# Branch-weight sums made in the last attention block, last weights loaded in the output stage, next input's sums ahead of theirs

**Trace summary.** The page is one execution under the profiler, slowest core; times in us unless marked ns, Lnnn a source line. Parts: engine busy times, 40 slices in busy tenths (PEclk is TensorE's granted clock), DMA queues, the critical chain, the costliest instruction groups (busy, mean ns, idle before and its releaser), DMA issues. The chain is left out here.

```text
span 4579.0 us, 62058 instructions
## 1 busy us (share of the span) xinstructions
PE 4237.6 (93%) x22261; PEld 2581.2 (56%) x22261; DVE 2649.2 (58%) x6147; ACT 1410.3 (31%) x2889; POOL 732.6 (16%) x750
## 2 busy tenths in 40 slices
PE   7899999999986999979889999999978989997998
PEld 5656656565642333335455454545447868776765
DVE  4544444434344333336468999999966655546665
ACT  1233333333320111113357301010147767660000
POOL 0011010110103555532142000000012121000000
PEclk9899999999987999989999999999989999998999
DMA  9765555556415878746463544544463242122331
GB/s 288 233 196 159 181 165 180 166 160 178 144 66 200 324 237 295 250 146 210 150 189 102 174 112 116 149 113 118 135 185 84 66 109 71 46 91 86 110 121 60
DMA packets 661913, 705.33 MB, mean 154 GB/s; under 512 B 195929, under 2 KB 514609, under 8 KB 648689
## 3 DMA queue, kind: packets, MB, share of 16 engines
q1 hardware_dynamic: 570192, 495.68, 36.2%
q0 software_dynamic: 63696, 185.05, 11.9%
q10 hardware_dynamic: 27728, 20.71, 1.4%
HBM read 770.36 MB, written 135.36 MB: 198 GB/s over the span
## 5 line engine op out<-in xcount | busy, mean ns | idle before, releaser
L2004 PE MATMUL l_unit<-l_xT,l_w 128*128 128x512 f32 x2048 | 912.9, 595 | 32.5 <-DMA l_xT<-mid_xn3T 28.8
L2004 PEld LDWEIGHTS l_unit<-l_xT,l_w 128*128 128x128 f32 x2048 | 388.6, 191 | 471.2 <-issue 458.6
L2105 DVE TENSOR_SCALAR_CACHE_REDUCE l_work<-l_score,l_trial 128x384 bf16<-128x384 f32 (+1 forms) x434 | 617.3, 1476 | 8.9
L430 PE MATMUL f_ring<-f_win,f_hT 128*128 128x512 f32 x1024 | 467.9, 614 | 16.5 <-issue 10.5
L1370 PE MATMUL e_ph<-e_gateup,e_rowsT 128*64 128x512 f32 x1536 | 343.8, 600 | 6.2 <-DVE e_rowsT L1537 5.0
L430 PEld LDWEIGHTS f_ring<-f_win,f_hT 128*128 128x128 f32 x1024 | 196.8, 196 | 259.3 <-issue 247.3
L2446 DVE CUSTOM_DVE_ANT_0 sparse_scores<-sparse_s,sparse_pen 128x512 f32<-128x512 f32 (+3 forms) x320 | 182.8, 609 | 183.5 <-PE sparse_s L126 166.2
L538 PE MATMUL f_ring<-f_wout,f_trio 128*128 128x512 f32 x512 | 226.6, 601 | 1.4 <-DVE f_trio L921 1.4
L1370 PEld LDWEIGHTS e_ph<-e_gateup,e_rowsT 128*64 128x64 f32 x1536 | 108.6, 138 | 205.5 <-issue 200.2
L1551 DVE TENSOR_TENSOR e_act<-e_ph,e_sig 128x256 f32<-128x256 f32 x48 | 20.4, 425 | 343.2 <-ACT e_sig L1417 343.2
L1680 PE MATMUL b_pp<-entry_w,b_xT 128*128 128x424 f32 (+1 forms) x512 | 208.3, 561 | 2.3 <-DVE b_xT L1782 2.3
(11 more groups left out here) (425 smaller groups left out, 7210.1 us busy)
## 6 DMA issues: line engine op xcount, KB each, us to landing
f_win<-in_w_in SPq DMA_DIRECT2D x64, 2048.0 KB, 8.1
l_w<-in_w_in SPq DMA_DIRECT2D x144, 512.0 KB
f_win<-in_w_in SPq DMA_DIRECT2D x128, 256.0 KB, 5.0
mid_ys<-e_out SPq DMA_DIRECT2D x48, 512.0 KB
f_wout<-in_w_ada SPq DMA_DIRECT2D x20, 1024.0 KB, 12.0
f_win<-in_w_in SPq DMA_DIRECT2D x16, 1024.0 KB, 6.9
mid_gzT<-l_out SPq DMA_DIRECT2D x64, 256.0 KB
o_gates<-mid_gzT SPq DMA_DIRECT2D x16, 1024.0 KB, 9.0
```

What stands on the lines that cost most here:

```text
L430: mm = nc.tensor.matmul(to[:, :], hT[:, k, :], w[:, k, :], start=(k == 0), stop=(k == KD - 1))
L2004: mm = nc.tensor.matmul(pu[n % 2][:, :], w[:, n % WB, k, :], xT[:, t % 2, k, :], start=(k == 0), stop=(k == KD - 1))
L2105: V.tensor_scalar(unread, score(b), at_least(b), None, op, ALU.add, accum_out=count[:, b:b + 1])
```

**Timings so far.**

| what | value |
|---|---|
| time, median of 3 runs | 4576.23 us (4575.94 to 4577.98) |
| profiled execution: its own time, and its span | 4580.85 us, 4579.0 us |
| output stage in the profile | 4129.8 to 4579.0 us |
| last TensorE matmul of the sparse attention / last VectorE result there | ends 4125.8 / ends 4126.5 us |
| VectorE idle in the last attention block, before its steps at 4105.19 and 4115.02 | 6.39 us and 3.46 us |
| sums of one branch's weights (`a_sums`, four operations) | 4129.86 to 4134.84 us |
| sums of one branch input (`b_sums`, four operations of 0.43 us) | 4134.93 to 4136.69 us |
| sums of the last weights (four operations of 2.29 us) | 4169.08 to 4178.30 us |
| granted TensorE clock, 4120 to 4130 / 4130 to 4140 / 4140 to 4150 us | 0.90 / 0.59 / 1.00 |
| granted TensorE clock, 4170 to 4180 / 4180 to 4190 / 4190 to 4200 us | 0.50 / 0.70 / 1.00 |
| DMA, 4130 to 4140 us | 313 GB/s |
| TensorE busy, 4180 to 4280 us | 98.2% |

**Task.**

```python
gate_a = sigmoid(za + b_merge[0]);  gate_b = sigmoid(zb + b_merge[1])
merged = gate_a * (ya @ w_branch_a) + gate_b * (yb @ w_branch_b)
h = h + merged @ w_out
return rms_norm(h, final_norm_gain)
```

**Modification.** The sums of both branches' weights move from the head of `stage_output` into the sparse attention's last block, after the row maxima of its steps p = 1 and p = 2, and the sums of the first branch-a input behind that block's last result. That input is loaded with the branch weights; the last weights (4 MB) are loaded at the head of `stage_output` instead, behind the first b input, the b gates and the a gates. The sums of input a1 (`sums_y(0, 1)`) go ahead of the sums of the last weights. `a_sums`, `b_sums` and `branch_halves` move out of the stage, and their tiles are allocated ahead of the sparse attention; their operations are unchanged.

```diff
@@ stage_attend, SyncE, after the last block's loads
-                    sp.dma_start(g.w_last[:], g.w_out_2[0].rearrange(...)).then_inc(g.w_out_loaded, 16)
+                    sp.dma_start(g.branch_in[:, 0, :, :], g.yaT.rearrange(...)[:, :, 0:2 * P]).then_inc(g.w_out_loaded, 16)
@@ stage_attend, VectorE, loop over steps (i, p)
                         for m in range(2):
                             rowmax(ni, 2 * np_ + m)
+                    if not banded and i == NB - 1 and p in (1, 2):
+                        if p == 1:
+                            v.wait_ge(g.w_out_loaded, 48)
+                        a_sums(v, V, branch_halves(g, p - 1)).then_inc(g.first_sums, 1)
+                        v.drain()
                     if p == PAIRS - 1:
                         inverse_sums(i)
...
                         gated(n)
+                if not banded:
+                    b_sums(v, V, branch_halves(g, 0)).then_inc(g.first_sums, 1)
+                    v.drain()
@@ stage_output, SyncE
+                    if n or i:
-                    sp.dma_start(y[:, n, :, :], ...).then_inc(y_loaded[n], 16)
+                        sp.dma_start(y[:, n, :, :], ...).then_inc(y_loaded[n], 16)
...
+                load_branch(1, 0)
                 load_branch(0, 0)
-                load_branch(1, 0)
+                sp.dma_start(wo[:], g.w_out_2[0].rearrange(...)).then_inc(last_loaded, 16)
                 load_x(0)
@@ stage_output, TensorE
                 pe.wait_ge(g.w_out_loaded, 48)
+                pe.wait_ge(g.first_sums, 3)
...
-                        if p == "P1":
-                            pe.wait_ge(y_loaded[n], 16 * (i + 1))
-                        if p == "P6":
-                            pe.wait_ge(y_sums, 2 * i + n + 1)
-                            if i == 0:
-                                pe.wait_ge(branch_sums, n + 1)
+                        if p == "P1" and n + i:
+                            pe.wait_ge(y_loaded[n], 16 * (i + n))
+                        if p == "P6" and n + i:
+                            pe.wait_ge(y_sums, 2 * i + n)
                     else:
                         if p == "P1":
                             pe.wait_ge(merged, i + 1)
+                            if i == 0:
+                                pe.wait_ge(last_loaded, 16)
@@ stage_output, VectorE
-                v.wait_ge(g.w_out_loaded, 48)
-                a_sums(v, V, branch_halves(0)).then_inc(branch_sums, 1)
-                v.drain()
-                sums_y(0, 0)
                 sums_y(1, 0)
-                a_sums(v, V, branch_halves(1)).then_inc(branch_sums, 1)
-                v.drain()
                 branch_a(0)
                 branch_b(0)
+                sums_y(0, 1)
+                v.wait_ge(last_loaded, 16)
                 b_sums(v, V, last_halves(0)).then_inc(last_sums, 1)
                 v.drain()
-                sums_y(0, 1)
                 v.wait_ge(w_loaded, 16)
```

More of the change, by code:

```diff
@@ L2135, in _, with branch_halves, a_sums, b_sums @@
                     V.scalar_tensor_tensor(out=row, in0=row, scalar=floor[:, b:b + 1], in1=rank[:, 0:n], op0=ALU.is_lt, op1=ALU.max).then_inc(marked, 1)
+def branch_halves(g, n):
+    lo, hi = slice(0, 2), slice(2, 4)
+    left, right = slice(0, 512), slice(512, D)
+    w, s = g.w_branches[:, n, :, :], g.branch_sums[:, n, :, :, :]
+    b, t = g.branch_in[:, n, :, :], g.branch_in_sums[:, n, :, :, :]
+    return dict(A11=w[:, lo, left], A12=w[:, hi, left], A22=w[:, hi, right], S3=w[:, lo, right], S1=s[:, 0, :, :], S2=s[:, 1, :, :], S4=s[:, 2, :, :],
+                B11=b[:, lo, 0:P], B21=b[:, hi, 0:P], B22=b[:, hi, P:2 * P], T3=b[:, lo, P:2 * P], T1=t[:, 0, :, :], T2=t[:, 1, :, :], T4=t[:, 2, :, :])
+def a_sums(eng, of, h):
+    of.tensor_tensor(h["S1"], h["S3"], h["A22"], ALU.add)
+    eng.drain()
+    of.tensor_tensor(h["S2"], h["S1"], h["A11"], ALU.subtract)
+    of.tensor_tensor(h["S3"], h["A11"], h["S3"], ALU.subtract)
+    eng.drain()
+    return of.tensor_tensor(h["S4"], h["A12"], h["S2"], ALU.subtract)
+def b_sums(eng, of, h):
+    of.tensor_tensor(h["T1"], h["T3"], h["B11"], ALU.subtract)
+    eng.drain()
+    of.tensor_tensor(h["T2"], h["B22"], h["T1"], ALU.subtract)
+    of.tensor_tensor(h["T3"], h["B22"], h["T3"], ALU.subtract)
+    eng.drain()
+    return of.tensor_tensor(h["T4"], h["B21"], h["T2"], ALU.subtract)
 def stage_attend(nc, g, banded):
@@ L2275, in _ @@
                         sp.dma_start(g.w_branches[:, n, :, :], w[0].rearrange("(k p) n -> p k n", p=P)).then_inc(g.w_out_loaded, 16)
-                    sp.dma_start(g.w_last[:], g.w_out_2[0].rearrange("(k p) n -> p k n", p=P)).then_inc(g.w_out_loaded, 16)
+                    sp.dma_start(g.branch_in[:, 0, :, :], g.yaT.rearrange("(k p) t -> p k t", p=P)[:, :, 0:2 * P]).then_inc(g.w_out_loaded, 16)
             @block.gpsimd
@@ L2515, in stage_output @@
         sem = x.enter_context(semaphores(nc, "output"))
-        wab, wo = g.w_branches, g.w_last
+        wo = sb("w_last", [P, KD, D])
         fg = sb("o_gain", [P, D])
-        ws = sb("o_branch_sums", [P, 2, 3, 2, 512])
         wt = sb("o_last_sums", [P, 3, 4, 512])
-        y = sb("o_y", [P, 2, 4, W])
-        yt = sb("o_y_sums", [P, 2, 3, 2, P])
+        y = g.branch_in
         gz = sb("o_gates", [P, 2, KD, W])
@@ L2532, in stage_output @@
         bank = [x.enter_context(nc.psum_tensor(f"o_bank{n}", [P, 512], F32)) for n in range(8)]
-        w_loaded, half_ready, branch_sums, last_sums, y_sums, merged, merged_sums, product, copied, summed, res, ssq, msq, rs, ready = map(
-            sem, "w_loaded half_ready branch_sums last_sums y_sums merged merged_sums product_done first_copied summed "
+        last_loaded, w_loaded, half_ready, last_sums, y_sums, merged, merged_sums, product, copied, summed, res, ssq, msq, rs, ready = map(
+            sem, "last_weights_loaded w_loaded half_ready last_sums y_sums merged merged_sums product_done first_copied summed "
                  "residual sum_squares mean_square rs_ready out_ready".split())
@@ L2539, in stage_output @@
         x_loaded, stored = sem("x_loaded"), sem("stored")
[L2541 to L2548, removed]
         def last_halves(i):
@@ L2556, in last_halves @@
                         B11=wo[:, lo, left], B21=wo[:, hi, left], B22=wo[:, hi, right], T3=wo[:, lo, right], T1=wt[:, 0, :, :], T2=wt[:, 1, :, :], T4=wt[:, 2, :, :])
[L2558 to L2574, removed]
         TERMS = dict(P1=("A11", "B11"), P2=("A12", "B21"), P3=("S4", "B22"), P4=("A22", "T4"), P5=("S1", "T1"), P6=("S2", "T2"), P7=("S3", "T3"))
@@ L2589, in load_branch @@
                         sp.wait_ge(product, products(AT["ab"[n], i - 1], "P3"))
-                    sp.dma_start(y[:, n, :, :], (g.yaT, g.ybT)[n].rearrange("(k p) t -> p k t", p=P)[:, :, cols]).then_inc(y_loaded[n], 16)
+                    if n or i:
+                        sp.dma_start(y[:, n, :, :], (g.yaT, g.ybT)[n].rearrange("(k p) t -> p k t", p=P)[:, :, cols]).then_inc(y_loaded[n], 16)
                     if i:
@@ L2598, in load_x @@
                     sp.dma_start(r[:], g.x2[i * W:(i + 1) * W, :].rearrange("(a p) n -> p a n", p=P)).then_inc(x_loaded, 16)
+                load_branch(1, 0)
                 load_branch(0, 0)
-                load_branch(1, 0)
+                sp.dma_start(wo[:], g.w_out_2[0].rearrange("(k p) n -> p k n", p=P)).then_inc(last_loaded, 16)
                 load_x(0)
@@ L2650, in _ @@
                 for q, (kind, i) in enumerate(QUADS):
-                    h = last_halves(i) if kind == "w" else branch_halves("ab".index(kind))
+                    h = last_halves(i) if kind == "w" else branch_halves(g, "ab".index(kind))
                     for p in PRODUCTS:
@@ L2743, in sums_y @@
                 def sums_y(n, i):
-                    v.wait_ge(y_loaded[n], 16 * (i + 1))
-                    b_sums(v, V, branch_halves(n)).then_inc(y_sums, 1)
+                    v.wait_ge(y_loaded[n], 16 * (i + n))
+                    b_sums(v, V, branch_halves(g, n)).then_inc(y_sums, 1)
                     v.drain()
@@ L2839, in build @@
             stage_attend(nc, g, True)
-        g.w_out_loaded = x.enter_context(nc.semaphore("w_out_loaded"))
+        g.w_out_loaded, g.first_sums = (x.enter_context(nc.semaphore(n)) for n in ("w_out_loaded", "first_sums"))
         g.w_branches = sb("w_branches", [P, 2, 4, D])
-        g.w_last = sb("w_last", [P, KD, D])
+        g.branch_sums = sb("branch_sums", [P, 2, 3, 2, 512])
+        g.branch_in = sb("branch_in", [P, 2, 4, 2 * P])
+        g.branch_in_sums = sb("branch_in_sums", [P, 2, 3, 2, P])
         stage_attend(nc, g, False)
```

**Predicted.** VectorE's chain of sums bounds the head of the output stage while TensorE waits. Earlier gates (5.5 us) and a1's sums first put a1's P6 14.8 us and w0 14.5 us earlier: 4561.7 us, range 4557 to 4567.5.

**After the run.** The edit hardly moved the run time (-0.33%).

| what | before | after |
|---|---|---|
| median of 7 runs each, us | 4574.71 (4569.88 to 4577.98) | 4558.49 (4555.56 to 4563.41) |
| ratio after / before, 95% interval | | 0.9967 (0.9957 to 0.9976), that is 11.0 to 19.7 us less |
| profiled execution: time, span, us | 4580.85, 4579.0 | 4559.29, 4557.4 |
| start of the output stage (its first DMA issue), us | 4129.81 | 4121.54 |
| output stage, from there to the end of the span, us | 449.2 | 435.9 |

The account below looks back on a forecast made before the run.

Parts of the forecast that it names:

- The main cause: Head of the output stage: VectorE's chain of sums is the bound; TensorE waits 7.87 us before a0, 16.36 before a1's P6.
- The order of the sums: Output stage: a1's sums go ahead of the last weights' 9.3 us of sums; a1's P6 starts 14.8 us earlier, near 4165.5.
- The sums made in the attention: Last attention block: first weight sums (5.0 us) fit a 6.39 us gap; second push the reciprocal to about 4116.6, losing nothing.
- The step that missed: Head of the output stage: gates, ending at 2.5 MB, land near 4139.5; `quad` a0 starts there, not at 4145.06: 5.5 us.
- The last weights, loaded late: Output stage: the last weights, loaded behind the gates, should have landed by 4155, well before they are needed.
- The way to a slower kernel: Output stage: last weights' 4 MB at some 85 GB/s land near 4189, w0 about 4203, 4585 us; chance of slower 0.03.
- the saving that it forecast for the stage: Output stage: w0 starts at about 4179.3 instead of 4193.83, 14.5 us earlier, and the end should move with it.

**Why the time fell, and which step of the prediction missed.**

The prediction, 4561.7 us with a range of 4557 to 4567.5, held the measured 4558.49. The main cause is as it had it: at the head of the output stage TensorE waited for a chain of sums on VectorE, and the change takes about 12.4 us out of that chain, by the start of the first product with the last weights (w0), 51.6 us into the stage instead of 64.0. Each product is made of seven half-size products in the order P1, P6, P7, P2, P5, P4, P3, and a0, b0 and a1 are the first products with the branch weights.

**The order of the sums: the larger part.** The prediction let the second step of product a1 (P6, which needs the sums of that input) start without waiting for the 9.3 us of sums of the last weights, and expected TensorE to work beside those. With only this swap made in the kernel before, w0 came 8.8 us earlier and the kernel took 4563.77 us (ratio 0.9979, 0.9970 to 0.9989). With the swap alone undone in the kernel after, TensorE's wait before P6 went from 7.04 back to 16.36 us, the value of the kernel before, and the kernel took 4566.17 us. The swap works because, once a1's sums are made, P6, P7, P2 and P5 need nothing that stands behind the last weights' sums on VectorE: they run beside these sums, and P4, which needs a bank that VectorE must first have read, waits 0.91 us.

**The sums made in the attention: free there, and 3.8 us.** The prediction held that the first of two sets of weight sums, 5.0 us each, fits VectorE's gap in the last attention block, and that the second only pushes back a reciprocal whose result is not needed at once. The block takes 40.1 us in both kernels, and VectorE still idles 7.60 us before it uses what depends on that reciprocal. In the output stage, adding up of product a0 on VectorE then starts at 11.45 us instead of 15.25: 3.8 us. With the swap undone in the kernel after, this part alone moved the start of a1's P6 by 4.3 us (50.49 to 46.21 us into the stage) and w0 by 5.5, of which 1.2 are a clock that came back sooner in that execution. Which part comes first matters to the split: of w0's 12.4 us the swap is 8.8 and the sums add 3.6, or the sums are 5.5 and the swap adds 6.9. The swap is the larger part either way.

**The step that missed: when the gates land.** The prediction took the landings of two inputs, 0.5 MB at 4133.64 and 2 MB at 4138.04, as a straight line, and put the gates, which now end at 2.5 MB, 9.7 us into the stage, for a saving of 5.5 us. They were read at 11.45 us, and the term measured 3.8. Even gates at 9.7 us would not have brought b0's end forward by 5.5 us: TensorE's own products up to a0's P5 end 11.0 us into the stage, which the prediction left out, and it then waited only 1.20 us for VectorE. By an estimate from that wait, gates in time would have given 3.8 and 1.2, that is 5.0 us. Down the chain, a1's P6 moved by 13.1 us instead of 14.8, and w0 by 12.4 instead of 14.5.

The last weights' 4 MB, queued right behind the gates, suggested themselves as the reason; with that load held back until the gates had landed, they were still read at 10.99 us, so it is not the main one. The lateness is there one load earlier. In the kernel before the straight line holds for all four loads: 0.5, 1.5, 2 and 3 MB landed 3.7, 6.7, 8.2 and 11.2 us into the stage. In the new order, with the two gates' loads of 1 MB in a row, 1.5 MB landed at 8.4 us, and at 8.2 with the last weights held back, although DMA moved 355 to 368 GB/s meanwhile, against 347 to 374 before. So the rate held and the landings did not; no run here tells which mechanism made it so. The Trainium skill's page "DMA: Bandwidth & Descriptors", section "Queues, rings and completion order", says that completion is not first-in-first-out for one issuing engine. The landings read here do not show it: the three loads ahead of the last weights' landed in the order of their issue, at 3.6, 8.4 and 11.4 us.

**The last weights, loaded late.** The prediction expected them about 25 us into the stage. VectorE waits for their landing right before their sums, and it began those without idling, at 37.3 us; the load, issued at 4123.13, landed 20.1 us later, at about 21.7 us. The way to a slower kernel, where their 4 MB arrive too late, did not come up: it reckoned with 85 GB/s, and DMA moved 407 GB/s from 4130 to 4140 us.

**Why the median fell by more.** The medians differ by 16.2 us (interval 11.0 to 19.7), or by 14.9 from the 4573.36 us that 25 later runs of the kernel before gave, and the stage by 13.3: 12.4 up to w0, and 0.9 in the last product after a short idle time, where the clock happened to stay low for less long (granted 0.73 around that product, 0.62 before). The stage lies inside the interval. In the profiled pair another 8.3 us lie ahead of the stage, and 9.0 us were there already at 1391 us of the span, far ahead of any code that the change touches. They do not belong to the change: each kernel's median less the length of its output stage is 4122.6 to 4124.9 us in all five kernels, with 4124.2 before (by the 25 runs) and 4122.6 after. The median came out 3.2 us below the prediction, and that it came so near is in part luck. The prediction started from 4576.23 us, the median of three runs, 2.9 us above that of the 25; the saving that it forecast for the stage, 14.5 us, was 1.2 to 2.1 us too large; and the two errors pull in opposite directions. What is left, about 1.6 us, is within the spread of the kernel before alone, 4564.92 to 4579.78 us over 25 runs.

**What to carry to other kernels.**

Where two consumers wait on one engine's list of preparations, put first what the other engine needs next, and the long piece behind it, if the other engine then has work that asks nothing of the list: 9.3 us of sums cost 0.9 us of waiting once they stood behind 1.8 us of others. Preparations can be moved into gaps of the stage before for nothing, if the step that they push back has slack of its own. Once the sums are gone from the head, look for the next thing that the engine waits for there, here a load, and size it with more room than a straight line through landings in another order of loads. Check too when the waiting engine's own work ends: TensorE's, at 11.0 us, capped what earlier gates could give.

**What the runs showed of the hardware.**

The clock's recovery after the same idle time differs between executions. After 16.36 us without a matmul the next 16 took 3.75 us and the 32 after them 4.80 in the kernel before; in the kernel after with the sums of the last weights put ahead again they took 3.53 and 3.74. After 4.25 us without a matmul the first eight of the last product (w7) took 6.02 us before and 5.14 after, and 5.19 to 5.37 in the three other kernels. The granted clock of the kernel before was 0.50 while TensorE idled at 4170 to 4180 us and 0.70 in the ten us after, that is first the lower of its two levels (1.2 GHz) and then a mix of both. The Trainium skill, in "TensorE: Matmul & The Clock Gate", section "HAM oscillation — how this bites in real kernels", warns that idle gaps throttle TensorE again; the trace agrees, with 0.50 in that gap. The recovery moved the start of w0 by up to 1.2 us where TensorE set the pace from P6 to w0 (12.3 us with the sums put ahead again, 13.5 before). In the kernel after, VectorE's sums ended last, so that TensorE waited 0.91 us all the same before P4.

The landing of a single load varied between executions. The same 0.5 MB load at the head of the stage's queue landed 3.6 us into the stage in the kernel after and 5.3 with the last weights held back, and yet the gates behind it were read at 11.45 and 10.99 us.
